# Ten row slots and five raw weight parts in place of nine slots and seven parts

## The chip, the cores and the metric

The kernel runs on one core of one Trainium2 chip. The metric is the device time of one execution in microseconds. All arithmetic is float32. TensorE multiplies (PE in the profile), VectorE (DVE), ScalarE (ACT) and GpSimd (POOL) work beside it, and SyncE (SP) issues transfers; each engine works through its own instructions in order and waits on semaphores for the others.

## The reference, cut to what matters

Two networks follow each other on 256 tokens of width 1024. The first is one layer: a gated mix of a chunked mLSTM and a block attention, then a gated FFN. The second has two layers; each has a mixer (layer 0 a short convolution with pooling, layer 1 a sparse attention beside a recurrence), a cross attention over 256 memory rows, and a PEER feed-forward. In PEER eight heads choose 16 of 16384 experts for each token, so each token takes 128 experts; an expert is a row of `u` and a row of `v`:

```python
def peer_ffn(h, wq, sub_keys, u, v):
    ...
    def block(start):
        xb = lax.dynamic_slice_in_dim(ht, start, PEER_BLOCK, axis=0)
        ...
        eid = jnp.take_along_axis(cand_id, pos, axis=-1).reshape(PEER_BLOCK, PEER_HEADS * PEER_TOPK)
        g = jax.nn.softmax(top, axis=-1).reshape(PEER_BLOCK, PEER_HEADS * PEER_TOPK).astype(xb.dtype)
        act = jax.nn.gelu(jnp.einsum('td,ted->te', xb, u[eid]))
        return jnp.einsum('te,ted->td', g * act, v[eid])

for l in range(DEPTH_2):
    ...
    h = h + memory_cross_attn(rmsnorm(h, xattn_norm[l]), mem_n, xattn_wq[l], xattn_wkv[l], xattn_wo[l])
    h = h + peer_ffn(rmsnorm(h, peer_norm[l]), peer_wq[l], peer_keys[l], peer_u[l], peer_v[l])
return rmsnorm(h, final_norm)
```

Two layers of 256 tokens with 128 experts of 2 x 1024 floats each are the bulk of what has to come from memory.

## The kernel before

**Weights.** All dense weights are 96 tiles of 128x4096, and each tile comes in four parts (`PARTS`) of 128x1024 floats, 0.5 MB. The loop at L664 to L676 on SP issues the 384 part loads in one order into the ring `W` of `RAW_RING` = 7 parts: part m waits until part m - 7 has been used up (`wait_used`, or `lo_made` for the tiles that are split). Ahead of a tile's first part the same loop issues the small table loads that belong to that place (`tables`, L632: gains, keys, masks, rows of constants), each with waits of its own. In the first half of the kernel most tiles are *split*: ACT writes a rounded copy into `W_hi` (L1603), POOL or DVE the rest into `W_lo` (L720, L2494), and PE multiplies the pieces (L841, L1214). Later tiles are *raw*: PE reads the part in `W` itself (L989).

**Expert rows.** PEER is done in four *chains* (`CHAINS`, two layers by two halves of 128 tokens), numbered 0 to 3. A chain has 128 gathers (`SEL`); gather j fetches for each of the 128 tokens (one a partition) its j-th expert, 2048 floats of `u` and `v`: 1 MB. So there are 512 of these rows, numbered n from 0 to 511, and row n goes into slot n % `RING`, with `RING` = 9. The slots lie in three places: three in the arena (`rows_a`), four over `W_hi` and `W_lo`, which are no longer needed then (`rows_b`), and two over `HT_hi` and `HT_lo` (`rows_c`). POOL issues the gathers in order (L788); ahead of each it waits until row n - 9 has been used up. Rows are used in groups of two (`GROUP`): DVE's `dots` (L2552 on, the products at L2561) takes both products with `u`, ACT turns them into weights and diagonal matrices (L1654 to L1665), and PE's `weigh` (L952) adds weight times `v` into a bank, eight 128x512 products for the two rows. For the groups listed in `ADDED_IN` the second row is added by DVE instead (L2575). `rows_done` counts the rows that PE has used, `row_added` those that DVE has.

**What runs beside what.** The rows of a chain are needed only by the next layer or at the end, so the groups of chain 0 are placed by hand between the dense work of chain 1's queries and the second layer's memory keys and values, those of chain 1 between the dense work for chain 2 (`o_`, `x_` and `p_` tiles with the suffix .2), those of chain 2 beside the dense work for chain 3 (suffix .3). Chain 3 has nothing beside it. So three times weights and rows are fetched in the same stretch, by SP's and POOL's queues, and the last 240 us are rows alone. The table loads of that part wait for lists that DVE makes (`lists_ready`).

```python
RAW_RING, SPLIT_RING = 7, 4
...
RING = 9
...
W = sb("W", [P, RAW_RING, PW])
...
if n >= RING and on_vector(n - RING):
    po.wait_ge(S_("row_added"), added(n - RING + 1))
elif n >= RING:
    po.wait_ge(rows_done, n - RING + 1 - added(n - RING + 1))
```

Of the kernel before, what the change touches and what calls it, by code (L numbers as in the profile page):

```python
# [32 lines left out]
P = 128  # L33
S = 256
NT = S // P
D = 1024
# [19 lines left out]
LEVELS = [128, 64, 32, 16, 8, 4, 2, 1]  # L56
PARTS = 4
PW = 4096 // PARTS
RAW_RING, SPLIT_RING = 7, 4
FIRST_LOWS = 3  # L60
RING = 9
DMA_SCRATCH = 4096
GROUP = 2
GROUPS = SEL // GROUP
# [269 lines left out]
def build(nc, io):  # L334
# [7 lines left out]
    with ExitStack() as ctx:  # L342
        def sb(name, shape, dt=F32):
            return ctx.enter_context(nc.sbuf_tensor(name, shape, dt))

        def sem(name):
            return ctx.enter_context(nc.semaphore(name))
# [7 lines left out]
        HT_lo = sb("HT_lo", [P, KD, S], F32R)  # L355

        W = sb("W", [P, RAW_RING, PW])
        wl_at = nc.sbuf_base
        W_hi = sb("W_hi", [P, SPLIT_RING, PW], F32R)
        lo_at = nc.sbuf_base  # L360
# [12 lines left out]
        def area(at, *shape):  # L373
            n = int(np.prod(shape))
            v = arena[:, at:at + n]
            if len(shape) == 1:
                return v
            names = "abc"[:len(shape)]
            return v.rearrange(f"p ({' '.join(names)}) -> p {' '.join(names)}", **dict(zip(names[1:], shape[1:])))
# [50 lines left out]
        rows_a = area(17024, 3, 2 * D)  # L430
        rows_b = nc.alloc_sbuf_tensor_at("rows_b", [P, 4, 2 * D], F32, offset=wl_at)
        rows_c = nc.alloc_sbuf_tensor_at("rows_c", [P, 2, 2 * D], F32, offset=ht_at)
        rows = [rows_a[:, i, :] for i in range(3)] + [rows_b[:, i, :] for i in range(4)] + [rows_c[:, i, :] for i in range(2)]
        diag = area(23168, DIAGS, P)
        p_act = area(24192, SEL)
        p_poly = area(24320, SEL)
# [64 lines left out]
        part_landed = [sem(f"part_landed{i}") for i in range(RAW_RING)]  # L501
        row_landed = [sem(f"row_landed{i}") for i in range(RING)]
        rows_done = sem("rows_done")
        named = {}

        def S_(name):
            if name not in named:
                named[name] = sem(name)
            return named[name]
# [62 lines left out]
        def wait_landed(eng, n, part):  # L572

            slot, turn = (PARTS * n + part) % RAW_RING, (PARTS * n + part) // RAW_RING
            eng.wait_ge(part_landed[slot], 16 * (turn + 1))
            return W[:, slot, :]

# [4 lines left out]
        def row_of(c, j):  # L582

            n = c * SEL + j
            return n, n % RING, n // RING

        def on_vector(n):

            return n % GROUP == 1 and n % SEL // GROUP in ADDED_IN[n // SEL]

        def added(n):

            return sum(on_vector(m) for m in range(n))
# [16 lines left out]
        def _(sp):  # L610
# [53 lines left out]
            for m in range(PARTS * len(tiles)):  # L664
# [8 lines left out]
                if part == 0:  # L673
                    tables(*tiles[n])
                sp.dma_start(W[:, m % RAW_RING, :], io["weights"][weight_no[n]][:, part * PW:(part + 1) * PW])\
                    .then_inc(part_landed[m % RAW_RING], 16)  # L676
# [8 lines left out]
        def _(po):  # L685
# [22 lines left out]
            def low(stage, i=None, begin=0, end=PARTS):  # L708
# [3 lines left out]
                for n in range(first + (i or 0), first + (i or 0) + count):  # L712
                    skipped = FIRST_LOWS if n == tile_no["z_qk"] else begin
                    assert parts_before(n) + skipped == lows[0]
                    for part in range(skipped, end):
# [3 lines left out]
                        po.wait_ge(S_("hi_made"), lows[0])  # L719
                        po.tensor_tensor(W_lo[:, slot, :], W[:, (PARTS * n + part) % RAW_RING, :],  # L720
                                         W_hi[:, slot, :].bitcast(F32), ALU.subtract).then_inc(S_("lo_made"), 1)
# [55 lines left out]
            for c, (l, t) in enumerate(CHAINS):  # L777
                for j in range(SEL):
# [3 lines left out]
                    elif j % (2 * PK) == 0 or (c, j) == (0, PK):  # L782
                        po.wait_ge(S_("eid_ready"), c * (PH // 2) + j // (2 * PK) + 1)
# [4 lines that stand above are left out]
                    po.indirect_dma_start(rows[slot], None, io[f"uv{l}"],  # L788
# [1281 lines left out]
        def _(v):  # L2070
# [189 lines left out]
            def first_low(part):  # L2260

                v.wait_ge(S_("hi_made"), part + 1)
                step(v.tensor_tensor(W_lo[:, part, :], W[:, (PARTS * tile_no["z_qk"] + part) % RAW_RING, :],
                                     W_hi[:, part, :].bitcast(F32), ALU.subtract), "lo_made")
# [224 lines left out]
            def low(stage, part, i=0):  # L2489
# [3 lines left out]
                v.wait_ge(S_("hi_made"), q + 1)  # L2493
                step(v.tensor_tensor(W_lo[:, q % SPLIT_RING, :], W[:, (PARTS * n + part) % RAW_RING, :],  # L2494
                                     W_hi[:, q % SPLIT_RING, :].bitcast(F32), ALU.subtract), "lo_made")
# [572 lines left out]
```

## Time and profile before

| | before |
|---|---|
| median of 3 runs | 2285.96 us (2284.58 to 2288.22) |
| profiled execution | 2284.09 us |
| its span in the trace | 2282.3 us |
| granted TensorE clock, mean | 0.968 |
| PE busy | 2018.8 us, 88% |
| DVE busy | 1513.8 us, 66% |
| ACT busy | 774.3 us, 34% |
| POOL busy | 945.0 us, 41% |
| moved by DMA | 777.34 MB, mean 341 GB/s |
| of it by the gathers' queue | 559.83 MB |
| of it by the weights' queue | 213.76 MB |

The busy shares are means over stages with different limits. The first 723 us hold the first network, layer 0's mixer and cross attention, and the lists of chain 0; the first gather stands at their end. From there to about 2266 us the rows are gathered, and a short norm and the output follow. The chain that ended last is by engine PE 46%, DMA 25%, DVE 22%, ACT 4%.

### The profile page before, as it was taken

What the parts mean: (1) busy time and instruction counts of PE and PEld (TensorE: products, weight loads), DVE (VectorE), ACT (ScalarE), POOL (GpSimd) and SP (SyncE); (2) the same over time, 40 slices, a digit from 0 to 9 for tenths busy, and PEclk for the clock granted to TensorE, in tenths of its full rate; (3) what the DMA queues carried; (4) which work ended last, traced back from release to release, by engine and by line L of the source; (5) the groups of instructions that cost most, each with busy time, mean ns of one, the idle gap of its engine ahead of it and who ended that gap; (6) DMA issues with size and microseconds to landing.
All of it is one profiled execution on the core that took longest, in us unless ns stands there. A gap on an engine that the chain in (4) does not pass through costs nothing.

```text
span 2282.3 us, 25138 instructions
## 1 busy us (share of the span) xinstructions
PE 2018.8 (88%) x8380; PEld 1271.2 (56%) x8380; DVE 1513.8 (66%) x3807; ACT 774.3 (34%) x1778; POOL 945.0 (41%) x692
## 2 busy tenths in 40 slices
PE   8999999999998999997878988879998988777776
PEld 4855589889776555442346554634565546233322
DVE  5788523143236688996767776858788578877755
ACT  2323244444142333333333332233424323333332
POOL 2721378757331334443433343232323333445552
PEclk9999999999999999999999998989999999999999
DMA  9666466666445999999999999999999999999996
GB/s 334 217 202 226 166 197 191 197 202 195 133 137 189 423 422 423 422 385 423 423 419 420 406 422 421 418 422 419 409 392 360 401 420 395 415 426 425 425 424 279
DMA packets 139761, 777.34 MB, mean 341 GB/s; under 512 B 15512, under 2 KB 17688, under 8 KB 73072
## 3 DMA queue, kind: packets, MB, share of 16 engines
q0 software_dynamic: 79248, 559.83, 59.7%
q1 hardware_dynamic: 58160, 213.76, 26.3%
q10 hardware_dynamic: 2224, 2.15, 0.3%
q8 instruction: 66, 1.08, 0.2%
q14 instruction: 63, 0.52, 0.1%
HBM read 774.62 MB, written 1.06 MB: 340 GB/s over the span
## 4 chain that ended last, share of the span: by engine, by line
PE 46%; DMA 25%; DVE 22%; ACT 4%; issue 2%; POOL 0%; SPq 0%; DVEq 0%; ACTq 0%; POOLq 0%
PE banks L841 16%; PE banks L952 14%; DMA rows_c<-in_uv,p_eid 8%; DMA arena<-in_uv,p_eid 7%; DMA rows_b<-in_uv,p_eid 6%; PE banks L989 5%; DMA W<-in_weights 3%; PE banks L1214 3%; DVE rows_b L2561 2%; DVE arena L2561 2%; PE banks L1043 2%; DVE arena L2074 2%; DVE rows_c L2561 2%; ACT arena L1656 2%; DVE arena L2080 1%
## 5 line engine op out<-in xcount | busy, mean ns | idle before, releaser
L952 PE MATMUL banks<-rows_b,arena 128*128 128x512 f32 x824 | 396.5, 621 | 80.4 <-ACT arena L1665 80.4
L788 POOL DMA_INDIRECT rows_b<-in_uv,p_eid x228 | 261.1, 1145 | 435.0 <-PE banks L952 377.6
L720 POOL TENSOR_TENSOR W_lo<-W,W_hi 128x1024 fp32r<-128x1024 f32 x135 | 330.1, 2462 | 203.2 <-ACT W_hi L1603 151.8
L952 PE MATMUL banks<-arena 128*128 128x512 f32 x612 | 301.0, 631 | 76.4 <-ACT arena L1665 76.2
L2561 DVE SCALAR_TENSOR_TENSOR rows_b<-rows_b,H 128x1024 f32<-128x1024 f32 x228 | 276.0, 1225 | 106.3 <-DMA rows_b<-in_uv,p_eid 103.1
L788 POOL DMA_INDIRECT arena<-in_uv,p_eid x171 | 199.3, 1165 | 351.7 <-PE banks L952 273.5
L1654 ACT ACTIVATE arena<-arena 128x2 f32<-128x2 f32 x256 | 52.0, 203 | 860.0 <-DVE arena L2080 859.5
L952 PEld LDWEIGHTS banks<-rows_b,arena 128*128 128x128 f32 x824 | 155.0, 195 | 281.5 <-issue 164.7
L2561 DVE SCALAR_TENSOR_TENSOR arena<-arena,H 128x1024 f32<-128x1024 f32 x171 | 207.3, 1225 | 81.4 <-DMA arena<-in_uv,p_eid 79.2
L952 PEld LDWEIGHTS banks<-arena 128*128 128x128 f32 x612 | 117.9, 201 | 230.9 <-issue 132.9
L1603 ACT ACTIVATE W_hi<-W 128x1024 fp32r<-128x1024 f32 x152 | 159.6, 1058 | 253.3 <-PE banks L841 158.0
L952 PE MATMUL banks<-rows_c,arena 128*128 128x512 f32 x404 | 200.2, 630 | 45.8 <-ACT arena L1665 45.8
L788 POOL DMA_INDIRECT rows_c<-in_uv,p_eid x113 | 132.3, 1170 | 196.8 <-PE banks L952 168.5
L1656 ACT ACTIVATE arena<-arena 128x1 f32<-128x1 f32 x512 | 198.0, 387 | 17.1
L841 PE MATMUL banks<-HT_hi,W_hi 128*128 128x256 f32 x640 | 183.4, 287 | 6.0 <-DVE W_lo L2494 3.7
L841 PE MATMUL banks<-HT_hi,W_lo 128*128 128x256 f32 x640 | 182.3, 285 | 0.0
L841 PE MATMUL banks<-HT_lo,W_hi 128*128 128x256 f32 x640 | 182.3, 285 | 0.0
L2561 DVE SCALAR_TENSOR_TENSOR rows_c<-rows_c,H 128x1024 f32<-128x1024 f32 x113 | 137.6, 1225 | 61.9 <-DMA rows_c<-in_uv,p_eid 60.4
L989 PEld LDWEIGHTS banks<-arena,W 128*128 128x128 f32 x1312 | 156.7, 196 | 23.3 <-issue 16.8
L989 PE MATMUL banks<-arena,W 128*128 128x128 f32 x1312 | 159.5, 279 | 6.7 <-DMA W<-in_weights 6.7
L1665 ACT ACTIVATE arena<-const,arena 128x128 f32<-128x128 f32 x460 | 162.4, 395 | 8.3
L952 PEld LDWEIGHTS banks<-rows_c,arena 128*128 128x128 f32 x404 | 77.0, 199 | 147.3 <-issue 81.2
(329 smaller groups left out, 3083.4 us busy)
## 6 DMA issues: line engine op xcount, KB each, us to landing
W<-in_weights SPq DMA_DIRECT2D x384, 512.0 KB, 7.1
sum_in<-in_sums POOLq DMA_DIRECT2D x24, 512.0 KB, 6.3
rows_b<-in_uv,p_eid POOLq DMA_INDIRECT x228, 14.5
gain<-in_rows SPq DMA_DIRECT2D x7, 512.0 KB, 14.7
gain<-in_rows POOLq DMA_DIRECT2D x6, 512.0 KB, 5.9
arena<-in_keys SPq DMA_DIRECT2D x3, 1024.0 KB, 11.1
arena<-in_uv,p_eid POOLq DMA_INDIRECT x171, 14.5
arena<-in_rows POOLq DMA_DIRECT2D x1, 2048.0 KB, 15.3
```

Of the source, the lines that this page charges most:

```text
L720: po.tensor_tensor(W_lo[:, slot, :], W[:, (PARTS * n + part) % RAW_RING, :], W_hi[:, slot, :].bitcast(F32), ALU.subtract).then_inc(S_("lo_ ...
L788: po.indirect_dma_start(rows[slot], None, io[f"uv{l}"], bass.IndirectOffsetOnAxis(ap=p_eid[:, t, j:j + 1], axis=0))\
L841: mm = pe.matmul(bank[:, out], x if stationary else y, y if stationary else x, start=start, stop=last)
L952: mm = pe.matmul(banks[:, plan.bank(f"p_v{c}", b), :], diag[:, m % DIAGS, :], rows[slot][:, D + b * BLK:D + (b + 1) * BLK], start=j == 0, ...
L989: mm = pe.matmul(bank[:, out], x if stationary else y, y if stationary else x, start=part + b + j == 0, stop=part == PARTS - 1 and b == le ...
L1043: mm = pe.matmul(bank, h0T[:, k, t * P:(t + 1) * P], w[:, j, :], start=(k == 0), stop=(k == KD - 1))
L1214: mm = pe.matmul(banks[:, plan.bank("down", 2 * c + t), :], x[:, k, t * P:(t + 1) * P], w[:, c * BLK:(c + 1) * BLK], start=(i + part + m = ...
L1603: act.activation(W_hi[:, q % SPLIT_RING, :], wait_landed(act, n, part), ACT.Copy).then_inc(S_("hi_made"), 1)
L1654: step(act.activation(p_tanh[:, e], p_poly[:, e], ACT.Tanh, scale=0.7978845608028654))
L1656: step(act.activation(p_w[:, j:j + 1], p_tanh[:, j:j + 1], ACT.Identity, scale=p_half[:, j:j + 1], bias=p_half[:, j:j + 1]), "weight_ready ...
L1665: act.activation(diag[:, m % DIAGS, :], ident, ACT.Copy, scale=p_w[:, j:j + 1])\
L2561: v.scalar_tensor_tensor(out=u, in0=u, scalar=1.0, in1=H[:, t, :], op0=ALU.mult, op1=ALU.mult, accum_out=p_act[:, j:j + 1]).then_inc(S_("r ...
```

## The change

The ring of raw weights gets five parts, the rows get a tenth slot, `row_d`, which is allocated right behind `W`. `W` shrinks by two parts of 4 KB a partition and `row_d` takes 8 KB, so that all later addresses stay the same. Nothing else is edited. All line numbers from L358 on are one higher.

```diff
-RAW_RING, SPLIT_RING = 7, 4
+RAW_RING, SPLIT_RING = 5, 4
 FIRST_LOWS = 3
-RING = 9
+RING = 10
...
         W = sb("W", [P, RAW_RING, PW])
+        row_d = sb("row_d", [P, 2 * D])
         wl_at = nc.sbuf_base
...
-        rows = [rows_a[:, i, :] for i in range(3)] + [rows_b[:, i, :] for i in range(4)] + [rows_c[:, i, :] for i in range(2)]
+        rows = [rows_a[:, i, :] for i in range(3)] + [rows_b[:, i, :] for i in range(4)] + [rows_c[:, i, :] for i in range(2)] + [row_d[:]]
```

The instructions of each engine and their order stay; slots and waits move. On POOL, at the first gathers of chain 0 (`arena` is `rows_a`, `in_uv` the experts of a layer, `p_eid` the chosen numbers), before and then after:

```order
L788 DMA arena<-in_uv,p_eid 128x2048 [waits first_eid_ready]
L788 DMA arena<-in_uv,p_eid 128x2048 x2
L788 DMA rows_b<-in_uv,p_eid 128x2048 x4
L788 DMA rows_c<-in_uv,p_eid 128x2048 x2
L788 DMA arena<-in_uv,p_eid 128x2048 [waits rows_done] x3
```

```order
L789 DMA arena<-in_uv,p_eid 128x2048 [waits first_eid_ready]
L789 DMA arena<-in_uv,p_eid 128x2048 x2
L789 DMA rows_b<-in_uv,p_eid 128x2048 x4
L789 DMA rows_c<-in_uv,p_eid 128x2048 x2
L789 DMA row_d<-in_uv,p_eid 128x2048
L789 DMA arena<-in_uv,p_eid 128x2048 [waits rows_done] x3
```

Ten gathers go out ahead of the first wait for a used row instead of nine. Since groups have two rows, a group's first gather waited for a second row of an earlier group with nine slots; with ten it waits for a first row.

On SP, at the table loads ahead of the tile `o_ik.2` (the first of the dense work for chain 2), before and then after:

```order
L675 DMA W<-in_weights 128x1024 [waits part_used]
L614 DMA arena<-in_rows 128x1024 [waits lists_ready,part_used]
L614 DMA arena<-in_rows 128x512
L614 DMA arena<-in_rows 128x128
L675 DMA W<-in_weights 128x1024
L675 DMA W<-in_weights 128x1024 [waits part_used]
L675 DMA W<-in_weights 128x1024 [waits pe_filled]
L675 DMA W<-in_weights 128x1024 [waits part_used] x3
```

```order
L676 DMA W<-in_weights 128x1024 [waits part_used] x3
L615 DMA arena<-in_rows 128x1024 [waits lists_ready,pe_filled]
L615 DMA arena<-in_rows 128x512
L615 DMA arena<-in_rows 128x128
L676 DMA W<-in_weights 128x1024
L676 DMA W<-in_weights 128x1024 [waits part_used] x3
L676 DMA W<-in_weights 128x1024 [waits pe_filled]
L676 DMA W<-in_weights 128x1024 [waits part_used] x3
```

The loads stand in the same place among the parts, but each part and each table load now stands behind the use of the part five back instead of seven back. At the very start SP issues five parts without a wait instead of seven.

## Rows read from the trace of the kernel before

**Rows 1.** The page, DMA rate in GB/s by 40 equal slices of the span.
```profile
GB/s 334 217 202 226 166 197 191 197 202 195 133 137 189 423 422 423 422 385 423 423 419 420 406 422 421 418 422 419 409 392 360 401 420 395 415 426 425 425 424 279
```

**Rows 2.** Windows: stretch, length, busy time of each engine, granted clock, DMA share, GB/s.
```profile
0.00:723.00 723.00, 692.93 (x3803) 544.22 (x3804) 346.02 (x573) 256.56 (x331) 352.41 (x180) 0.99 0.59 194
723.00:2266.00 1543.00, 1320.25 (x4567) 724.94 (x4566) 1161.73 (x3216) 514.92 (x1440) 592.62 (x512) 0.96 1.00 412
980.00:1030.00 50.00, 49.49 (x112) 21.82 (x113) 45.70 (x148) 15.88 (x49) 20.32 (x18) 0.97 0.94 379
1184.00:1206.00 22.00, 15.65 (x67) 9.34 (x67) 13.74 (x29) 7.05 (x19) 7.60 (x7) 1.00 1.02 420
1206.00:1330.00 124.00, 115.63 (x550) 74.18 (x550) 98.47 (x243) 48.08 (x139) 43.40 (x41) 0.99 1.01 414
1484.00:1512.00 28.00, 21.24 (x50) 8.70 (x49) 11.43 (x26) 9.23 (x26) 11.86 (x12) 0.94 1.01 420
1628.00:1820.00 192.00, 180.61 (x810) 114.28 (x811) 148.92 (x384) 68.43 (x189) 64.79 (x56) 0.97 0.98 385
1905.00:1935.00 30.00, 27.95 (x142) 18.15 (x140) 24.47 (x51) 10.46 (x28) 15.18 (x12) 1.00 0.96 371
1980.00:2000.00 20.00, 19.69 (x40) 8.18 (x39) 17.74 (x47) 8.35 (x25) 10.62 (x9) 0.87 0.99 396
2010.00:2250.00 240.00, 182.97 (x386) 72.79 (x385) 165.52 (x464) 80.44 (x242) 118.89 (x96) 0.96 1.01 425
```

**Rows 3.** Row gathers of POOL (L788), 723 to 2266 us: idle time before them, landing.
```profile
  PE banks L952: 819.6, 408
...
DMA to landing us min/median/max: 5.5/14.5/25.6
```

**Rows 4.** Timeline of DVE in the last stretch: start, us, instruction, wait.
```profile
...
2171.28 1.23 DVE L2561 SCALAR_TENSOR_TENSOR rows_b<-rows_b,H 128x1024 f32<-128x1024 f32 x1 [1.17 <-DMA rows_b<-in_uv,p_eid]
...
2176.26 1.23 DVE L2561 SCALAR_TENSOR_TENSOR rows_c<-rows_c,H 128x1024 f32<-128x1024 f32 x1 [1.18 <-DMA rows_c<-in_uv,p_eid]
...
```

**Rows 5.** Timeline of DVE where weights are fetched beside the rows.
```profile
1160.27 1.22 DVE L2561 SCALAR_TENSOR_TENSOR rows_b<-rows_b,H 128x1024 f32<-128x1024 f32 x1 [1.29 <-DMA rows_b<-in_uv,p_eid]
...
1171.60 1.23 DVE L2561 SCALAR_TENSOR_TENSOR rows_c<-rows_c,H 128x1024 f32<-128x1024 f32 x1
...
```

**Rows 6.** Chain of waits that ended last: start, us, what.
```profile
...
1184.14 21.75 DMA rows_c<-in_uv,p_eid
...
1494.09 17.49 DMA arena<-in_uv,p_eid
...
1603.37 22.26 DMA rows_c<-in_uv,p_eid
...
2265.83 1.24 DVE rows_c L2561 x2
...
```

**Rows 7.** Waits of SP, 900 to 1030 us: total, times, longest.
```profile
SPq L641 <- DVE small L2851: 58.7, 1, 58.7
```

**Rows 8.** Weight parts that SP issued from 1600 to 1612 us.
```profile
DMA to landing us min/median/max: 16.7/18.2/19.1
```

**Rows 9.** Timeline of PE at the ends of the last two weight bursts.
```profile
1482.17 2.05 PE L989 MATMUL banks<-arena,W 128*128 128x128 f32 x16 [1.66 <-DMA W<-in_weights]
...
1914.80 3.73 PE L989 MATMUL banks<-arena,W 128*128 128x128 f32 x32
```

**Rows 10.** Weight parts that SP issued from 1885 to 1925 us.
```profile
L675 SPq DMA_DIRECT2D W<-in_weights x5: 328/328/328, 1887.0 to 1900.8; - x5
...
DMA to landing us min/median/max: 13.5/15.5/17.6
```

**Rows 11.** Weight parts that SP issued from 1140 to 1185 us.
```profile
DMA to landing us min/median/max: 21.5/26.2/29.1
```

**Rows 12.** Timeline of ACT around the first parts of down.
```profile
433.06 1.06 ACT L1603 ACTIVATE W_hi<-W 128x1024 fp32r<-128x1024 f32 x1 [1.38 <-DMA W<-in_weights]
437.28 1.06 ACT L1603 ACTIVATE W_hi<-W 128x1024 fp32r<-128x1024 f32 x1 [3.16 <-PE banks L1214]
```

## The prediction, made before the changed kernel ran

> **What bounds the kernel now.** I read the share of the span in 40 slices first, then the windows by stage, then the waits of POOL and PE, then the chain of waits. The slices [rows 1] show two kernels in one: mostly around 200 GB/s in the first 13 of 40, about 420 from there on. The windows say the same in totals [rows 2]: before 723 us PE is busy 693 us while DMA moves 194 GB/s at a share of 0.59; after it come 1543 us at 412 GB/s and a share of 1.00, with PE busy 1320 of them. The last 240 us, where only rows are left to fetch, run at 425 GB/s, the best rate shown. So the first 723 us are PE's, and the other 1543 us belong to the transfers, minus those places where the transfers run below 425.
>
> What feeds the transfers: POOL's gathers wait 819.6 us, 408 times, for PE's `weigh` to free a slot [rows 3], and yet a row lands only 14.5 us (median) after its issue: several are always queued, and a wait for a slot mostly costs nothing. Alone, two rows take 4.98 us (2171.28 to 2176.26), so a row, 1 MB, costs 2.49 us [rows 4]. While weights are also queued, the pieces of DVE that take a row as it lands begin at 1160.27, twice between, and at 1171.60, three steps of 3.78 us [rows 5]: a row and one weight part (0.5 MB) share that time, and 1.57 MB in 3.78 us is again about 416 GB/s. The chain that ended last agrees: its long pieces there are rows that land [rows 6].
>
> **Where a slot can earn anything.** In a stretch that already runs at 420 to 425 GB/s, one more row in the queue only waits longer. It earns where the rate dips because all slots are full and held by compute. The loss of a stretch is its length times (1 - rate/425) [rows 2]: 50 x (1 - 379/425) = 5.4 us in 980 to 1030, 124 x (1 - 414/425) = 3.2 in 1206 to 1330, 192 x (1 - 385/425) = 18.1 in 1628 to 1820, 30 x (1 - 371/425) = 3.8 in 1905 to 1935, 20 x (1 - 396/425) = 1.4 in 1980 to 2000. The whole loss, 1543 x (1 - 412/425), is 47 us; the other 15 us lie thinly over saturated stretches (420 instead of 425), and no slot helps them. A dip that compute makes ends with compute: the tenth slot lets the transfers run one row further before they stop, so it recovers at most one row, 2.49 us, per dip, and no more than the dip loses.
>
> **The change part by part.** Instructions and their order on all five engines stay; no byte is added. What moves is which earlier row a gather waits for (ten back, not nine), which earlier weight part SP waits for (five back, not seven), and the table loads, which stand in SP's order ahead of a tile's first part and so behind a wait two parts later. The two edits pay each other in SBUF: 7 x 0.5 + 9 MB and 5 x 0.5 + 10 MB are both 12.5 MB. The sum is made against the profiled execution, 2284.1 us (span 2282.3), 1.9 below the median of the runs shown, 2286.0.
>
> - *980 to 1030.* DVE is busy 45.7 of 50 us there, rows wait for it, the loss is 5.4. SP meanwhile stands at a table load until DVE has the lists ready, one wait of 58.7 us [rows 7], so the weight ring is not what is full and its smaller size costs nothing by then. The slot gives one row: **-2.5** (from -2.5 to 0).
> - *1206 to 1330.* The share is 1.01 while the rate is 414, so the engines are busy all the time and only less efficient. Nothing to recover: **0** (from -2.5 to 0).
> - *1628 to 1820.* PE is busy 180.6 of 192 us: compute sets the length, and a fuller ring shortens nothing inside. But its start is set by a row that lands at 1603.37 + 22.26 = 1625.6 [rows 6], and the weight parts that SP issues between 1600 and 1612 land 16.7 to 19.1 us after issue, so they are queued in front of it and beside it [rows 8]. They are the tail of seven parts that fill the ring and then rest in it. With five, two parts, 1 MB, drop out in front of that row: **-2.5** (from -2.5 to 0). They are fetched later inside the stretch, which has 18.1 us of idle transfer time as cover; without that cover the term is 0.
> - *1905 to 1935.* The last weights are used here. PE's last dense piece takes two parts from 1914.80 on, 3.73 us, so the second's turn is at 1916.7 [rows 9]. That part is issued at 1900.8, and the five issued from 1887.0 to there land 13.5 to 17.6 us later [rows 10]; PE shows no wait for it, so it is there by 1916.7, and by 13.5 at the earliest at 1914.3: a spare of 0 to 2.4 us, I take 1.2. Five parts instead of seven are asked for two parts later, 2 x 3.78 = 7.6 us while a row goes with each. Against it stand the 5.0 us by which everything runs earlier, and that weights get the whole rate (0.5 MB in 1.25 us) whenever the ten rows are full. The slot alone gives 2.5, full lateness costs 7.6 - 1.2 = 6.4. I take **0** (from -2.5 to +6.4), nearer the gain, since the transfers never idle while a part is queued.
> - *1980 to 2000.* No weights are left; the slot recovers the dip: **-1.4** (from -1.4 to 0).
> - *Weight bursts at 1143 to 1182 and 1436 to 1484.* PE already waits 1.66 us for the last part of the second [rows 9], and in the first a part lands 26.2 us (median) after its issue [rows 11]: seven in flight at 3.78 are 26.4. With five in flight the last parts come up to 7.6 us later. Cover: behind both bursts the chain waits for a row anyway (21.75 us from 1184.14, 17.49 from 1494.09 [rows 6]), PE being idle 22 - 15.65 = 6.4 and 28 - 21.24 = 6.8 us there [rows 2], and those rows no longer queue behind the two deferred parts. **0** (from 0 to +7.6 once).
> - *The first 723 us.* DMA is at 0.59, so a part that is asked for comes soon. The tightest place I find is the FFN's `down`: ACT gets a part at 433.06 after 1.38 us of waiting, and its next split already waits 3.16 us for PE [rows 12], so the spare is 1 to 3 us and a part asked for two places later can eat it. Some start-up parts too are asked for later. **+0.5** (0 to +1.5).
> - *The end.* The last row lands at 2265.8 and 16.5 us of the span follow [rows 6]: unchanged.
>
> Sum: -2.5 + 0 - 2.5 + 0 - 1.4 + 0 + 0.5 = **-5.9 us**, 2278.2 against the profiled execution, 2280.1 against the median; I put 2279.0 between. About 0.2% (4.6 us) is what a measurement of this kernel can tell from no change, so faster means below 2281.4.
>
> One rule would forbid the gains. The best rate in the windows is 425 GB/s, and even the deepest dip moves 371 [rows 2]. The Trainium skill, "DMA: Bandwidth & Descriptors", in "Where 436 GB/s comes from", says that for HBM to SBUF the memory side binds at about 358 GB/s and that 435 is the ceiling of the SBUF ports. By 358 nothing here could be below its limit, each term above would be 0 and the time 2284 or worse. The trace disagrees: 412 GB/s over 1543 us. I give that rule 1 in 100, inside the first rival.
>
> **Rivals.**
> 1. *No difference.* The stock of data fetched ahead is 12.5 MB before and after. Where both rings stand full, the tenth row is bought with two weight parts that must be moved later through the same saturated queue. Then only the stretch without weights, 1980 to 2000, gains: -1.4 + 0.5, some 2283.2 on the profiled time, 2285.1 on the median. For it: the saturated windows, and gathers that queue 14.5 us for a 2.49 us transfer. Against it: in 980 to 1030 the weight ring is not full. Chance 0.32.
> 2. *Slower: the weight tail starves PE.* The late parts hold PE's in-order stream; the `weigh` steps behind them wait too, slots are freed late, and the row queue runs dry after the burst. Price: 7.6 us at one of the two bursts, 6.4 at 1905 to 1935, so -5.9 + 14.0 = +8.1, 2292. It decides from the point where the queue of rows empties while PE waits: a DMA share under 1 in 1484 to 1512. For it: the PE wait of 1.66 us shows a burst with no spare. Against it: 6 to 7 us of idle PE behind each. Chance 0.18.
> 3. *More than forecast.* The slot also gives its row at 1905 to 1935 (-2.5) and in 1206 to 1330 (-2.5): about -11, 2273. It needs the weights' lateness fully covered. Chance 0.10.
>
> That the change does nothing can't be: with seven parts SP issues seven before its first wait, with five five.
>
> **How the numbers follow.** Forecast 0.40, with its own range of 2275 to 2281.4; with rival 3 that makes faster 0.50, same 0.32, slower 0.18. The range 2270 to 2292 takes in rivals 1 and 3 and most of 2.
>
> **What would show it.** Right: the rate in the five dips a little higher, 425 at the end unchanged, the last row landing about 6 us earlier, with 2.5 of it present by 1120 us and 5 by 1825. PE waiting several us for weights at the end of both bursts, and the row waits behind them that much shorter. Wrong: the start of chain 0 (723 us) moved by more than 1.5 us; PE's end of the last dense piece (1918.5) later than before; a DMA share below 1 behind a burst; or no shift at all by 1120 us.

## The result, and the profile after

The changed kernel takes 2306.9 us (median of 6 runs, 2301.5 to 2310.3) against 2284.8 us for the one before (2283.9 to 2288.2): a ratio of 1.0094 with a 95% interval of 1.0084 to 1.0104, some 22 us slower. The forecast was 2279, with a range that ended at 2292.

The span grew by the same amount, from 2282.3 to 2304.3 us. The first thing to ask is where on the way these 22 us appear. The first gather of chain 0 is a good mark. In the timeline of POOL (start, us, instruction, wait) of the kernel before and then of the changed one it is:

```profile
723.60 1.02 POOL L788 DMA_INDIRECT arena<-in_uv,p_eid  x1 [46.51 <-DVE p_eid L2080]
```

```profile
746.01 1.02 POOL L789 DMA_INDIRECT arena<-in_uv,p_eid  x1 [46.52 <-DVE p_eid L2081]
```

All of it is there at the first gather: 746.01 - 723.60 = 22.4 us. What follows, from the first gather to the end, takes as long as before within half a microsecond in these two executions; part of that is TensorE's clock, as shown below. To compare that part, the windows of the changed kernel are taken 22.4 us later (the columns are those of [rows 2]):

```profile
745.40:2288.40 1543.00, 1311.21 (x4568) 719.85 (x4567) 1161.31 (x3216) 516.05 (x1440) 595.39 (x512) 0.97 1.00 413
1002.40:1052.40 50.00, 48.35 (x109) 21.46 (x110) 44.24 (x145) 16.83 (x51) 21.43 (x19) 0.97 1.00 408
1228.40:1352.40 124.00, 114.83 (x547) 74.62 (x546) 96.36 (x240) 47.15 (x137) 39.66 (x40) 0.97 1.00 403
1506.40:1534.40 28.00, 22.81 (x91) 12.69 (x90) 16.20 (x37) 9.23 (x26) 14.91 (x12) 1.00 0.98 384
1650.40:1842.40 192.00, 178.39 (x821) 114.56 (x822) 151.45 (x390) 69.09 (x190) 65.39 (x58) 1.00 1.00 402
1927.40:1957.40 30.00, 25.21 (x126) 16.23 (x125) 20.63 (x46) 10.46 (x28) 10.72 (x9) 1.00 0.87 341
2002.40:2022.40 20.00, 19.42 (x40) 8.08 (x40) 18.00 (x48) 8.36 (x25) 11.62 (x8) 0.88 1.01 425
2032.40:2272.40 240.00, 183.03 (x383) 72.89 (x383) 165.38 (x464) 80.42 (x242) 113.01 (x96) 0.96 1.01 424
```

Against [rows 2] the whole stretch reads 413 GB/s in place of 412, and the last one 424 in place of 425. In between much has moved. The dip that lay at 980 now runs at 408 instead of 379, the long one at 402 instead of 385, the one at 1980 at 425 instead of 396. But 1228 to 1352 fell from 414 to 403, the stretch behind the second weight burst from 420 to 384 with a share of 0.98, and the one at the last weights from 371 to 341. In data that is rate difference times length: +1.5, +3.3 and +0.6 MB gained, -1.4, -1.0 and -0.9 MB lost, and 1.0 MB was owed at the start, since two parts less lay in the ring when the first row was gathered (139.7 MB had moved by then, 140.7 before). What remains of 5.4 MB gained is 1 MB, about what one execution differs from another (see the ninth experiment).

PE shows the same as a shift. Below are the scores of chain 3's cross attention in the timeline of PE before, and then, of the changed kernel, these scores and the last two weight parts:

```profile
1819.59 3.62 PE L1391 MATMUL banks<-x_kT,arena 128*128 128x256 f32 x16
```

```profile
1839.70 3.62 PE L1392 MATMUL banks<-x_kT,arena 128*128 128x256 f32 x16
...
1934.51 2.05 PE L990 MATMUL banks<-arena,W 128*128 128x128 f32 x16 [1.69 <-DMA W<-in_weights]
...
1941.40 2.05 PE L990 MATMUL banks<-arena,W 128*128 128x128 f32 x16 [1.10 <-DMA W<-in_weights]
```

At the scores PE is 1839.70 - 1819.59 = 20.1 us late, 2.3 less than at the first gather. But these 2.3 us are not shown to be the trade's. The row that starts the long stretch, which DVE takes at 1625.7 us before (the row that lands then in [rows 6]), is taken later by 24.4 us, 2.0 more than at the first gather. In DVE's timeline of the changed kernel:

```profile
1650.04 1.23 DVE L2562 SCALAR_TENSOR_TENSOR rows_c<-rows_c,H 128x1024 f32<-128x1024 f32 x1 [3.18 <-DMA rows_c<-in_uv,p_eid]
```

From there 4.3 us are won, at two places where PE had the lower of its two clocks before and has the full one now: 1.3 us at 1630 us (granted 0.50 from 1630.2 to 1633.6 before, 1.00 at 1652.6 to 1656.0 now) and 3.0 us at 1757 us. Whether the change has a part in the first is not shown. The second place is eight 128x512 products of `weigh`, ahead of which PE stands 2.33 us in both traces. The windows around them, before and then after:

```profile
1757.29:1763.90 6.61, 6.61 (x9) 2.76 (x10) 6.30 (x16) 2.62 (x8) 1.07 (x1) 0.54 0.54 187
```

```profile
1780.30:1784.00 3.70, 3.63 (x9) 1.67 (x10) 3.53 (x12) 2.70 (x9) 1.06 (x1) 1.00 0.81 323
```

The eight products take 6.67 us at a granted clock of 0.54 (nearly all of it at 1.2 GHz) and 3.70 us at 1.00 (2.4 GHz). The kernels of experiments 9 and 10 are that of before up to row 359, which lies behind this place, and take 5.08 us at 0.74 and 3.70 us at 1.00 for them. So the clock of these products differs between executions of the same instructions.

The last part, whose turn was at 1916.7 [rows 9], begins at 1941.40, 24.7 us late, and PE now waits 1.69 and 1.10 us for parts. The chain that ended last has two weight parts there (start, us, what), where that of before had no piece of weights:

```profile
...
1906.00 13.52 DMA W<-in_weights
...
1925.34 16.01 DMA W<-in_weights
...
```

From there 2.7 us come back, and the end is 22.0 us late.

By the rows that DVE takes, the shift is 22.4 us at the first gather, 24.4 at the start of the long stretch, 20.1 at its end, 22.7 behind the last weights (1964 us) and 22.0 from 2083 us on. Without the 3.0 us at 1757 us the changed kernel would lose some 2.6 us behind the first gather as well (22.0 + 3.0 - 22.4); this is an estimate from these shifts.

**The front.** Where do the 22.4 us arise? ACT waits for weight parts 15 times instead of 8, and 71.9 us instead of 53.4 (waits ahead of the first gather; total, times, longest):

```profile
ACT W_hi L1604 <- DMA W<-in_weights: 71.9, 15, 24.9
```

Of all the waits for loads in the front only those for weight parts grow by more than 1.3 us, and no engine waits for one of the table loads that stand among the parts in SP's order. So the tables are not what is late.

The places are found by laying the same instruction of both kernels side by side. The first stage sums two modulation tiles on DVE. Its timeline before, then after:

```profile
28.63 5.48 DVE L2080 SCALAR_TENSOR_TENSOR arena<-W,st,arena 128x512 f32<-128x512 f32 x7
...
36.83 2.77 DVE L2245 TENSOR_SCALAR x_kT<-banks,st 128x128 f32<-128x128 f32 x8
```

```profile
36.78 1.54 DVE L2081 SCALAR_TENSOR_TENSOR arena<-W,st,arena 128x512 f32<-128x512 f32 x2 [1.01 <-DMA W<-in_weights]
38.71 1.54 DVE L2081 SCALAR_TENSOR_TENSOR arena<-W,st,arena 128x512 f32<-128x512 f32 x2 [0.38 <-DMA W<-in_weights]
...
42.23 2.77 DVE L2246 TENSOR_SCALAR x_kT<-banks,st 128x128 f32<-128x128 f32 x8
```

Seven sums ran in one piece of 5.48 us before. Now they come in pairs with a wait for a part between them, and the transposed input (`x_kT`) begins 42.23 - 36.83 = 5.4 us late. The further places stand in the timelines of ACT, before and after:

```profile
162.42 0.38 ACT L1644 ACTIVATE arena<-banks 128x256 f32<-128x256 f32 x1 [5.41 <-PE banks L925]
...
280.29 1.06 ACT L1603 ACTIVATE W_hi<-W 128x1024 fp32r<-128x1024 f32 x1 [1.99 <-DMA W<-in_weights]
285.33 1.06 ACT L1621 ACTIVATE H<-X 128x1024 f32<-128x1024 f32 x1 [3.98 <-DVE X L2211]
```

```profile
173.53 0.38 ACT L1645 ACTIVATE arena<-banks 128x256 f32<-128x256 f32 x1 [6.75 <-PE banks L926]
...
292.96 1.06 ACT L1604 ACTIVATE W_hi<-W 128x1024 fp32r<-128x1024 f32 x1 [6.32 <-DMA W<-in_weights]
301.70 1.06 ACT L1604 ACTIVATE W_hi<-W 128x1024 fp32r<-128x1024 f32 x1 [7.68 <-DMA W<-in_weights]
302.66 1.04 ACT L1622 ACTIVATE H<-X 128x1024 f32<-128x1024 f32 x1
...
451.42 1.06 ACT L1604 ACTIVATE W_hi<-W 128x1024 fp32r<-128x1024 f32 x1 [4.80 <-DMA W<-in_weights]
...
460.61 1.06 ACT L1604 ACTIVATE W_hi<-W 128x1024 fp32r<-128x1024 f32 x1 [3.51 <-PE banks L1215]
```

At the first layer's attention, where ACT copies transposed weights (L1644, now L1645), the shift is 173.53 - 162.42 = 11.1 us; the split copies of the z tiles came late in between. Their way to this place goes over POOL and DVE, at DVE's sums of the convolution, before and then after:

```profile
71.42 2.46 DVE L2330 SCALAR_TENSOR_TENSOR arena<-arena,cols 128x256 f32<-128x256 f32 x6
```

```profile
81.02 11.08 DVE L2331 SCALAR_TENSOR_TENSOR arena<-arena,cols 128x256 f32<-128x256 f32 x6
```

Before, POOL had made its pieces of `W_lo` by 70.4 us and stood idle until 75.8, and these sums ran in that gap. Now POOL works on late pieces from 73.6 to 80.6 us, a step of DVE on 128x8 takes 2.10 us there instead of 0.17, and the sums begin 9.6 us late. Half of the 24 sums take 0.48 us or less in the kernel before, and the longest, beside a piece of POOL, 2.67 us. The rest, 1.5 us, is the clock, see below.

At the squares of the norm ahead of the FFN (L1621, now L1622) it is 302.66 - 285.33 = 17.3, and at the second tile of `down` 460.61 - 437.28 [rows 12] = 23.3; a later place gives 0.9 back (by the clock again).

The norm shows the mechanism most plainly. ACT splits two parts of `ff_u0` ahead of that norm in its program order. Before, the second split was done at 281.4 and the norm waited for DVE's sum. Now ACT stands 7.68 us at the second split, waiting for a part, and the norm behind it in the same queue waits too, although its own input is there from 296.6 us on: 6 of the 17.3 us. The part is late because SP could not ask for it. In SP's waits from 285 to 302 us and PE's timeline:

```profile
SPq L676 <- PE banks L1063: 11.3, 3, 8.6
```

```profile
296.25 7.03 PE L1063 MATMUL banks<-W,arena 128*128 128x512 f32 x16
```

SP waits up to 8.6 us for L1063, the products of the raw tile `ada10`, which PE begins at 296.25; a part takes 7.03/4 = 1.8 us. `ada10` stands ahead of `ff_u0` in the ring, its four parts lie there unused until PE comes to them, and with five places only one part of the next tile fits behind them. The second has to wait until PE has used the first raw part (298.0), then lands 3.5 us later: 301.6. With seven places three parts of the next tile lie ready. `down` behind `ada11` is the same picture (4.80 us of waiting at 451.42). At the start it is the parts of the raw modulation tiles themselves that come late.

Behind these stalls the clock adds to the loss. PE stands 4.88, 5.92 and 3.04 us ahead of its products at 123, 310 and 456 us, where it stood 0.73, 0.21 and 0 us before. At the same products, before and then after, around the norm:

```profile
286.30:301.30 15.00, 12.86 (x56) 7.38 (x55) 10.60 (x22) 5.50 (x10) 5.63 (x3) 1.00 0.55 175
```

```profile
305.00:320.00 15.00, 9.34 (x40) 6.96 (x41) 10.24 (x21) 4.39 (x6) 7.34 (x4) 0.66 0.32 110
```

The granted clock is 0.66 there instead of 1.00, so PE has 1.2 GHz instead of 2.4 for part of the time, and it is 0.51 from 123.05 to 126.5 us and 0.66 from 456 to 461 us, 1.00 at the same products before. PE's shift grows by 1.5, 1.7 and 1.2 us at the three places, 4.4 of the 22.4 us. Around the norm it recurs where five parts are in force there, at 0.50 from 304.7 to 314.7 us in experiment 3 and from 295.1 to 305.1 in experiment 11; that the stall brings it is likely by this, but not shown. At 508 us it goes the other way: PE stands 2.8 us in both, the clock is 0.64 from 505 to 514.5 us before and 0.82 at the same products after, and 1.1 us come back.

### The profile page after: what moved, and what is told of

It reads as the page before. It is cut to its first block, busy times and chain, and to the rows that moved or that the text cites. A ratio compares the mean times of both kernels' runs of the same rounds, so it can differ in the third digit from the quotient of the medians.

```text
span 2304.3 us, 25138 instructions
## 1 busy us (share of the span) xinstructions
PE 2017.0 (88%) x8380; PEld 1268.5 (55%) x8380; DVE 1514.9 (66%) x3807; ACT 775.7 (34%) x1778; POOL 948.0 (41%) x692
## 4 chain that ended last, share of the span: by engine, by line
PE 45%; DMA 29%; DVE 20%; ACT 3%; issue 2%; POOL 1%; DVEq 0%; ACTq 0%; SPq 0%; POOLq 0%
PE banks L842 15%; PE banks L953 13%; DMA W<-in_weights 9%; DMA arena<-in_uv,p_eid 8%; PE banks L990 5%; DMA rows_b<-in_uv,p_eid 5%; DMA rows_c<-in_uv,p_eid 3%; DMA row_d<-in_uv,p_eid 3%; PE banks L1215 3%; DVE rows_b L2562 2%; DVE arena L2562 2%; DVE arena L2075 2%; PE banks L1044 2%; DMA arena<-bias_scratch 1%; ACT arena L1657 1%
## 5 line engine op out<-in xcount | busy, mean ns | idle before, releaser
L953 PE MATMUL banks<-rows_b,arena 128*128 128x512 f32 x740 | 353.5, 614 | 64.9 <-ACT arena L1666 64.9
L789 POOL DMA_INDIRECT rows_b<-in_uv,p_eid x204 | 237.1, 1162 | 365.4 <-PE banks L953 336.9
L953 PE MATMUL banks<-arena 128*128 128x512 f32 x576 | 277.9, 620 | 79.2 <-ACT arena L1666 79.1
L789 POOL DMA_INDIRECT arena<-in_uv,p_eid x155 | 182.0, 1174 | 387.5 <-PE banks L953 323.4
L2562 DVE SCALAR_TENSOR_TENSOR rows_b<-rows_b,H 128x1024 f32<-128x1024 f32 x204 | 247.5, 1224 | 83.5 <-DMA rows_b<-in_uv,p_eid 81.0
L953 PEld LDWEIGHTS banks<-rows_b,arena 128*128 128x128 f32 x740 | 139.1, 195 | 243.3 <-issue 149.6
L2562 DVE SCALAR_TENSOR_TENSOR arena<-arena,H 128x1024 f32<-128x1024 f32 x155 | 187.6, 1225 | 62.2 <-DMA arena<-in_uv,p_eid 59.7
L953 PE MATMUL banks<-rows_c,arena 128*128 128x512 f32 x364 | 180.0, 622 | 38.1 <-ACT arena L1666 38.1
L789 POOL DMA_INDIRECT rows_c<-in_uv,p_eid x102 | 119.7, 1174 | 183.4 <-PE banks L953 169.2
L2562 DVE SCALAR_TENSOR_TENSOR rows_c<-rows_c,H 128x1024 f32<-128x1024 f32 x102 | 124.8, 1224 | 47.3 <-DMA rows_c<-in_uv,p_eid 45.8
## 6 DMA issues: line engine op xcount, KB each, us to landing
rows_b<-in_uv,p_eid POOLq DMA_INDIRECT x204, 17.3
arena<-in_uv,p_eid POOLq DMA_INDIRECT x155, 17.3
```

The costliest lines, as they stand in the source:

```text
L789: po.indirect_dma_start(rows[slot], None, io[f"uv{l}"], bass.IndirectOffsetOnAxis(ap=p_eid[:, t, j:j + 1], axis=0))\
L953: mm = pe.matmul(banks[:, plan.bank(f"p_v{c}", b), :], diag[:, m % DIAGS, :], rows[slot][:, D + b * BLK:D + (b + 1) * BLK], start=j == 0, ...
L2562: v.scalar_tensor_tensor(out=u, in0=u, scalar=1.0, in1=H[:, t, :], op0=ALU.mult, op1=ALU.mult, accum_out=p_act[:, j:j + 1]).then_inc(S_("r ...
```

## The experiments

Eleven kernels were run. Two theories stood against each other: F, all of the loss is the five-part ring ahead of chain 0, by the places above; and S, the loss comes from sharing the transfers between late weights and more rows. Rings whose size changes on the way are written as a table of turns, from which slot, former owner and landing count of each part are computed:

```python
RAW_TURNS = [(0, [0, 1, 2, 3, 4, 5, 6]), (196, [0, 1, 2, 3, 4])]
def raw_slots(parts):
    ...
        start, order = [t for t in RAW_TURNS if t[0] <= m][-1]
        slots.append(order[(m - start) % len(order)])
```

SP then waits for the former owner of a part's slot, whichever it is.

**1. Seven parts, then five, with ten slots.**

```diff
-RAW_RING = 5
+RAW_TURNS = [(0, [0..6]), (196, [0..4])]
-rows = ... + [row_d[:]]
+rows = ... + [W[:, 5:7, :].rearrange("p a b -> p (a b)")]
```

> Ten slots; the weight ring has seven parts up to part 195 (tile x_q) and five from part 196 on; the tenth slot lies over the two parts that are given up. Theory F (all of the loss is the five-part ring ahead of chain 0, 22.4 us there, and what follows nets -0.4): the first gather comes back to 723.6 +- 1 us, the time is 2284.8 - 0.4 = 2284.4 (2282 to 2287); the last dense piece still ends some 2.5 us late (24.9 - 22.4), then is made up. Rival S (the loss comes from weights and rows sharing the transfers with five parts): the first gather at 723.6 but the time stays above 2300.

2287.5 us (11 runs), a ratio of 1.0012 (1.0002 to 1.0022). Timeline of POOL, then windows:

```profile
723.86 1.02 POOL L813 DMA_INDIRECT arena<-in_uv,p_eid  x1 [46.51 <-DVE p_eid L2105]
```

```profile
980.00:1030.00 50.00, 46.78 (x110) 20.81 (x110) 44.48 (x146) 16.82 (x51) 19.38 (x19) 1.00 1.00 411
1484.00:1512.00 28.00, 23.21 (x97) 13.24 (x95) 16.43 (x38) 8.94 (x26) 14.00 (x12) 1.00 0.97 384
1905.00:1935.00 30.00, 24.38 (x136) 16.84 (x135) 22.65 (x52) 9.07 (x25) 10.91 (x9) 1.00 0.88 341
1980.00:2000.00 20.00, 15.94 (x33) 6.95 (x34) 19.14 (x51) 8.47 (x26) 9.60 (x7) 0.91 1.01 425
```

The first gather is back, and with it all but some 3 us. F holds for the front, S falls as the cause of the 22 us. F's -0.4 us for what follows missed: the time is 3.1 us above what it gave and just outside the range, and the last part begins at 1922.00, 5.3 us late where 2.5 had been expected. So the rest of the change loses a little: the dips at 980 and 1980 are filled (411 and 425), 1484 and 1905 fell to 384 and 341.

**2. The same with nine slots.** The tenth slot and its two lines are taken out; the ring still shrinks at part 196.

> As the first, but with nine slots, so only the weight ring shrinks from part 196 on. If the slot earns what the dips suggest (about one row, 2.5 us, at the dip of 980 to 1030 and one at the end of the weights): 2284.4 + 2.5 to 5 = 2287 to 2289.5. If the slot only moves waits about: 2284.4, the same as with ten. The late weight parts at the last dense pieces should be there in either case.

2286.5 us (11 runs), 1.0012 (1.0003 to 1.0021): the same as with ten. Windows:

```profile
980.00:1030.00 50.00, 49.15 (x108) 21.62 (x109) 43.11 (x143) 16.21 (x49) 20.38 (x18) 0.93 0.97 379
1905.00:1935.00 30.00, 25.25 (x127) 16.78 (x128) 20.50 (x46) 10.45 (x28) 11.28 (x11) 1.00 0.83 322
1980.00:2000.00 20.00, 18.19 (x36) 7.76 (x37) 18.74 (x48) 8.46 (x27) 9.29 (x8) 0.83 0.99 394
```

The slot does what it was expected to do locally: without it the dips at 980 and 1980 stay at 379 and 394. In the total it can't be told from nothing. The last part is late here too, as expected: it begins at 1918.8 us in place of 1916.7. My 2.5 to 5 us for the slot in this setting missed.

**3. Nine slots and five parts throughout** (the slot alone undone: `RING = 9`, `row_d` left unused).

> Undoes the slot alone: nine slots, five parts throughout. Theory F: first gather at 746.0 as with the change, so the second kernel of this call plus 22.4: 2309.5 to 2312 if the slot earns 2.5 to 5, 2307 if it earns nothing. Rival S': if it were the slot that cost time, 2285.

2309.9 us (4 runs), 1.0121 (1.0102 to 1.0140); the first gather in the timeline of POOL:

```profile
743.07 1.01 POOL L806 DMA_INDIRECT arena<-in_uv,p_eid  x1 [46.50 <-DVE p_eid L2098]
```

The loss stays without the slot, so it is the ring's. The start of chain 0 here is 19.5 us late instead of 22.4 with the same program up to there: single executions differ by that much, here from 27 us on. The time lies where a slot that earns 2.5 to 5 us would put it, but the four runs spread from 2305.6 to 2316.2 us and the interval overlaps that of the changed kernel (1.0084 to 1.0104), so what the tenth slot earns with five parts stays open.

**4 and 11. Five parts up to part 59 only, and from 60 to 159 only**, with nine slots.

```diff
+RAW_TURNS = [(0, [0..4]), (60, [0..6])]
...
+RAW_TURNS = [(0, [0..6]), (60, [6, 0, 1, 2, 3]), (160, [6, 0, 1, 2, 3, 4, 5])]
```

> Nine slots; five parts up to part 59 (end of gate7), seven from part 60 on. Theory F by places: the loss arises where a raw tile is followed by a split one, +11.1 us by the end of gate3 (start and z tiles), and the later places (w_out, ff_u0, down) cost nothing with seven: first gather at 723.6 + 11.1 = 734.7, time 2284.8 + 11.1 = 2296. If slack later in the front gives the lateness back (a part waits 30 us unused ahead of the gates), 2285. If the loss is instead one that needs five parts everywhere, 2285 to 2290.

> The complement of the kernel with five parts until part 60: nine slots, seven parts up to part 59, five from 60 to 159, seven from 160 on. Theory F by places: nothing at the start and the z tiles; w_out, ff_u0 and the first tile of down lose together 22.4 - 11.1 = 11.3 us: first gather at 734 to 735, time 2294 to 2296. If the loss were only at the start: 2284.

2292.7 us (6 runs), 1.0035 (1.0023 to 1.0047), and 2294.2 us (4 runs), 1.0052 (1.0036 to 1.0067). First gathers:

```profile
732.88 1.01 POOL L805 DMA_INDIRECT arena<-in_uv,p_eid  x1 [46.50 <-DVE p_eid L2097]
```

```profile
734.33 1.02 POOL L805 DMA_INDIRECT arena<-in_uv,p_eid  x1 [46.55 <-DVE p_eid L2097]
```

9.3 and 10.7 us late, where 11.1 and 11.3 had been expected: together 20.0, between the 19.5 and 22.4 of five parts throughout. The loss belongs to the places: half arises ahead of part 60, by the trace at the start and the z tiles, half behind it, by the trace at `ff_u0` and `down`. Later slack gives none of the first half back (8.9 us at the attention, 9.3 at the first gather): parts that rest 30 us ahead of the gates don't help what stood late before them.

**6. Six parts throughout, nine slots.**

> Nine slots and six parts throughout. Theory F (each place where a four-part raw tile stands ahead of a split one loses what the ring cannot fetch behind it): with six, two parts of the next tile fit instead of one, so roughly half of the 22.4 us: first gather at 729 to 736, time 2290 to 2297. If the loss were a threshold that six parts clear: 2285. If six lose as much as five: 2307.

2290.1 us (10 runs), 1.0022 (1.0011 to 1.0032):

```profile
726.80 1.01 POOL L805 DMA_INDIRECT arena<-in_uv,p_eid  x1 [46.51 <-DVE p_eid L2097]
```

The first gather is only 3.2 us late: not half of 22.4, as I had put it, but a seventh. Two parts of the next tile behind a raw one nearly suffice in the front. The time, 6.0 us above before (5.0 by the ratio), lies at the edge of what I had put, but by another way: some 2 to 3 us of it arise behind the first gather.

**5. Seven parts again for the last weights**, ten slots. From part 365 on two parts of the ring lie in `x_kT`, the memory keys, which no one reads after chain 3's scores.

```diff
+RAW_TURNS = [(0, [0..6]), (196, [0..4]), (365, [7, 8, 4, 0, 1, 2, 3])]
+if raw_slot[m] >= RAW_RING: return x_kT[:, 4 * i:4 * i + 4, :]
```

> As the first kernel (ten slots, seven parts up to part 195, then five), but from part 365 on the ring has seven parts again: two of them lie in the memory-key tensor x_kT, which is dead after the last cross-attention scores. Theory P (what the rows beside weights win is given back at the last weights, because two parts are asked for later and everything behind them waits): the last dense piece ends where it did before the change (1918.5 or earlier), and about 1 MB, 2.5 us, comes back: 2287.5 - 2.5 = 2285.0. Rival Q (the deeper queue of rows makes the last weights late, not the ring): no change from the first kernel, 2287.5.

2281.8 us (12 runs), 0.9994 (0.9983 to 1.0004): 5.7 us below the first experiment, 4 by the ratios (0.9994 against 1.0012), more than the 2.5 expected. Windows, then PE at the last part:

```profile
1905.00:1935.00 30.00, 26.77 (x108) 14.95 (x106) 24.01 (x55) 10.67 (x32) 14.50 (x13) 1.00 1.01 415
```

```profile
1912.30 2.05 PE L1018 MATMUL banks<-arena,W 128*128 128x128 f32 x16 [1.22 <-DMA W<-in_weights]
```

415 GB/s instead of 341 at the last weights, and the last part's turn is at 1912.30 instead of 1922.00 in the first experiment. Of these 9.7 us 3.9 are there at the scores already (1816.11 and 1819.96), ahead of part 365, and are not the edit's. From the scores to the last part PE loses 5.0 us against before with ten slots and five parts, 5.9 with nine slots and five parts (experiment 2), and wins 0.8 here. So the ring, not the deeper queue of rows, made the last weights late.

**7. Eight slots, seven parts.** `RING = 8`, and `rows_c` gives one slot.

> Eight slots, seven parts throughout: one slot less than before and nothing else. First gather at 723.6 in any case. If a slot is worth what the dips suggest, 2.5 us or more: 2287 or later. If rows already queue deep enough and a slot is worth about 1 us (what ten against nine gave with five parts): 2285.5.

2292.2 us (7 runs), 1.0040 (1.0026 to 1.0054). Windows:

```profile
1905.00:1935.00 30.00, 23.57 (x116) 14.79 (x114) 21.90 (x49) 9.57 (x26) 11.12 (x11) 1.00 0.87 340
1980.00:2000.00 20.00, 16.24 (x33) 6.94 (x34) 18.07 (x47) 8.47 (x26) 8.74 (x7) 0.83 0.93 352
```

The first gather is where it was; the ninth slot is worth some 8 us, above both of the sizes that I had named. 352 GB/s at 1980 and 340 at 1905, against 396 and 371 [rows 2], show where 1.8 MB of it, 4.2 us, arise. So slots do matter, and the step from nine to ten matters little because nine nearly fill the dips.

**8. The trade the other way**, eight slots and nine parts from part 210 on.

> The trade the other way round: eight slots, and from part 210 on nine weight parts, the last two in the place of the second slot over HT_lo. Stock theory (12.5 MB ahead, whichever kind): within 2 us of before, 2283 to 2287. If a weight part is worth more than half a row slot (five against seven parts cost 2 to 3 us with nine slots): faster, 2281 to 2283. If slots are worth more: 2288 or later.

2291.2 us (9 runs), 1.0031 (1.0020 to 1.0043). Windows:

```profile
1980.00:2000.00 20.00, 14.92 (x30) 6.37 (x31) 18.10 (x49) 7.62 (x24) 8.30 (x6) 0.91 0.89 344
```

Two more parts buy back 1 us of the 8 at most, which can't be told from nothing. "12.5 MB ahead, whichever kind" is wrong: at the end, where no weights are left, only slots hold anything, and 1980 to 2000 runs at 344 GB/s.

**9 and 10. A tenth slot that costs nothing, late**: seven parts throughout, and from row 360 on a tenth slot in `x_kT`; then also three more in `W` from row 396 on.

```diff
+ROW_TURNS = [(0, [0..8]), (360, [9, 0..8])]
+rows += [x_kT[:].rearrange("p a b -> p (a b)")]
```

> Seven parts throughout, nine slots up to row 359 and ten from row 360 on, the tenth in the memory-key tensor x_kT, which is dead by then: the slot alone, nothing paid for it, in the last third. Theory P: it earns what the dips there lose, at most 2.5 us of the 3.8 at 1905 to 1935 and 1.4 at 1980 to 2000: 2284.1 - 3.9 = 2280.2 (2279 to 2282). Rival: a slot is worth nothing where rows and weights are queued already: 2284.

> As the one before, and from row 396 on three more slots in W, after the last weights. Theory: rows alone move at 425 GB/s already, and the only dip left there is 1.4 us, so no more than the kernel before it: 2280.2 (within 1.5 us of it). If deeper queues still earn: 2278 or less.

2282.1 us (11 runs), 0.9997 (0.9988 to 1.0006), and 2283.0 us (11 runs), 1.0000 (0.9991 to 1.0010). Windows of the first of the two:

```profile
1905.00:1935.00 30.00, 27.14 (x120) 16.15 (x119) 24.29 (x55) 11.53 (x32) 14.20 (x12) 1.00 1.01 424
1980.00:2000.00 20.00, 18.16 (x42) 7.53 (x40) 15.80 (x42) 7.71 (x24) 12.33 (x12) 1.00 1.01 425
```

Both dips are gone, 424 and 425 GB/s, as the sizes said, and thirteen slots add nothing to ten, as the theory had it. Yet the medians are 1.8 and 1.0 us better than before, where 3.9 was expected, and neither is clear of no change. Up to row 359 these two programs are that of before, and still their data moved by 1117 us differs from it by 0.8 to 1.0 MB: executions differ by as much as one slot earns. In the ninth's the first gather stands at 721.84 us, 1.8 earlier than before; the granted clock from 505 to 514.5 us is 1.00 there and was 0.64.

## Why the prediction was wrong, step by step

- **The first 723 us, +0.5 (0 to 1.5): this step failed, with 22.4 measured.** I looked at the spare of one place, `down`, from the wait there [rows 12], and took "a part that is asked for comes soon" for cover. It does come soon, 3.5 us after its issue; but it is asked for only when a raw tile ahead of it in the ring is used, and PE, DVE and the in-order ACT stand until then. I had named a start of chain 0 moved by more than 1.5 us as a sign of being wrong, and that is what came. The wait should have been costed at each place where a four-part raw tile precedes a split one: what still fits behind four resting parts is three with seven places, two with six, one with five. It is the term "SP waits for the part five back" that I stated and then did not follow to who is queued behind it; nor did the sum have a term for the clock that falls behind such stalls (4.4 us).
- **980 to 1030, -2.5.** The dip is filled (408 for 379), 1.5 MB or 3.4 us. But 1.0 MB of that was owed from the start, the two parts less that were fetched ahead. I had written that the smaller ring costs nothing by then; the payment falls due at this place: by the end of the dip 0.2 MB more than before have moved, but DVE takes the rows 22.8 us late around 1117 us (1139.27 for 1116.43), so of the 2.5 us that should have shown by 1120 none does.
- **1628 to 1820, -2.5.** The shift at the scores is 20.1 after 22.4, 2.3 gained, which is the size that I forecast, but by luck. The term had the stretch start earlier, because two parts drop out in front of its row; that row came 2.0 us later instead (24.4), so this step failed too. What won time inside the stretch is the clock, 4.3 us, and 3.0 of these at products for which experiments 9 and 10 show that the clock differs without the change.
- **Weight bursts, 0.** PE was late and the row wait behind mostly covered it, but not wholly: 384 GB/s at a share of 0.98 where rival 2 set its point at a share below 1, some 1.0 MB or 2.4 us.
- **1905 to 1935, 0 (-2.5 to +6.4).** From 20.1 to 24.7: +4.6 us at the last part, inside the bounds but at their bad end. The argument that transfers never idle while a part is queued held up to 1935 us (share 1.01 or more) and did not help: rows take their turn with the parts, so parts landed 15.6 to 16.8 us after an issue that itself came later. Then the transfers ran dry while PE stood for the last part, at a share of 0.76 from 1935 to 1941 us and 0.52 from 1946 to 1951, as rival 2 had it. Experiment 5 undoes it with two parts.
- **1980 to 2000, -1.4.** The rate is as forecast, 425 for 396; of the time some 0.7 us stay (22.7 us late ahead of it, 22.0 from 2083 us on).
- **1206 to 1330, 0.** The rate fell by 11 GB/s. The ninth experiment's program, unchanged up to there, also lost 1.2 MB on the kernel before in that stretch, so this is not shown to be the change.
- **The rivals.** Rival 1 came near for what it spoke of: behind the first gather the trade nets close to nothing, though a small loss (experiment 1: 0.12%, 0.02 to 0.22) and not the 1.4 us that it let the last dip gain. Rival 2 named two real places, but its price was smaller and another place decided. None of the rivals lay in the front, and the range was too narrow because the front had a range of 1.5 us.
- The Trainium skill, "DMA: Bandwidth & Descriptors", in "Where 436 GB/s comes from", puts the memory side's limit for such transfers at about 358 GB/s, a stack's 716 divided by two cores. This program runs on one core: the kernel before moved 412 and the changed one 413 GB/s over the 1543 us, and the dip at 1905 rose from 371 to 424 when it was given a slot (experiment 9): the trace disagrees, and the dips were losses, not a limit.

The best version here, seven parts in front, five with ten slots in the middle, seven again at the last weights (2281.8 us), is some 23 us below the changed kernel by the ratios (0.9994 and 1.0094); against the kernel before its interval includes no change.

## What to carry to other kernels

A ring's size is not a matter of bytes per second alone. Where one loader feeds tiles that rest until a late consumer reaches them, count for each tile boundary how many loads of the next tile fit behind the resting ones, and follow each load that no longer fits to the in-order engine that stands for it and to what is queued there. When two buffers trade space, cost both over the whole program, above all in the stretch that the trade is not meant for, and book what is no longer fetched ahead as a debt that falls due at the first dip. And before a shift between two traces is called a gain, look at the granted clock at the place where it arises.

## What the runs showed of the hardware that was not expected

Two executions of the same instructions differ by 2 to 3 us at the first gather (743.07 and 746.01 with five parts, 721.84 and 723.60 with seven) and by about 1 MB of data moved at 1117 us. The granted clock is one reason: eight products of 128x512 took 6.67, 5.08 and 3.70 us at 0.54, 0.74 and 1.00 in executions of the same instructions. A stall of PE may cost twice: behind stalls of 3 to 6 us that the change made the clock was 0.51 to 0.66 instead of 1.00. Beside a piece of POOL a sum of DVE took up to 2.67 us instead of 0.48. The worth of a place in a ring falls steeply: the sixth weight part is worth some 16 to 19 us ahead of the first gather and the seventh 3; the ninth row slot some 8 us over the whole kernel and the tenth, from row 360 on, less than 2.
